# Two modulation vectors of a transformer block: from VectorE row products to TensorE products with one moving column

## The chip, the cores and the metric

The kernel runs on one core of a Trainium2 chip. The metric is the device time of one execution in microseconds (us), lower is better; the figure used is the median of several executions. A profile is taken of one execution, and all rows below come from it.

## What is computed

The kernel runs two transformer blocks over 1024 tokens of width 1024, all in fp32. Only the first steps of the first block matter here. A conditioning vector `c` (1024 numbers) gives six modulation vectors of 1024 numbers each, and the first two of them shift and scale the normalised tokens:

```python
mod = silu(c) @ w_ada + b_ada            # w_ada is 1024 x 6144
shift1, scale1, gate1, shift2, scale2, gate2 = split(mod, 6)
h = rms_norm(x, g_norm1) * (1 + scale1) + shift1
q, k, v, ... = split(h @ w_in)
```

The projection `h @ w_in` is computed in three matrix products per tile, with each fp32 operand split into a high half (rounded to the matrix engine's fast fp32 form) and a low half (the remainder): high x high, high x low, low x high.

## The kernel before

One `Kernel` object holds the tokens in SBUF (`k.x`, in the trace `residual`, eight tiles of 128 tokens by 1024), eight PSUM banks and two slots for projection weights. A stage of the program is a block in which every engine has its own list of instructions, in order; engines meet through semaphores, and a block ends when all its engines have ended. SP (and, for some loads, ACT) issues DMA transfers in the order of its list, and a wait in that list holds back all that stands behind it.

`setup` (lines 130 to 170) makes an identity matrix and two small rows of bias. `first_norm` (lines 218 to 331) is the block that the change rewrites. `project` (line 491 on) is the block after it, called for `lin_T` and `lin_V`; its first call continues the product that `first_norm` begins.

What `first_norm` does, engine by engine:

- SP (line 239): loads `c` broadcast over the 128 partitions, the biases and the gains; then eight token tiles of 512 KB; then the first chunk of the projection weights (`lin.early(sp, "load", 1)`, 1 MB); then 16 rows of `w_ada` transposed, 512 KB each (`mods.load`, line 198), into a ring of six buffers, where each load from the seventh on waits until the row six before it has been summed; then the second weight chunk; then six more rows for the next block.
- DVE (line 298): token statistics, one root for all, then eight normalised tiles `y`. After that, for each of the eight blocks t of 128 features: two products of a row tile with `silu(c)` (`multiply`, line 207, 128x1024), two small column operations of the block before (`columns_of`, line 316), and the low half of the block two before (`lower`, lines 323 to 327: one 128x1024 scale-and-shift, one 128x1024 subtraction).
- ACT (line 256): `silu` of `c`, the root, sixteen copies of transposed tiles from PSUM to `zT`; then per block t two sums over a row tile (`accumulate`, line 212, 128x1024 with an accumulating output), and the high half of the block before (`upper`, line 269).
- PE (line 283): 64 transposes of `y` (128x128), four to a PSUM bank, over eight banks; then `lin.first_products` (line 452 to 467): for each block t, as soon as its low half is there, twelve products of 128x128 weights with 512 moving columns into four banks.
- POOL: the low half of the weight chunks (`lin.lo`, line 407), which needs ACT's high half (`lin.hi`, line 398).

Rows 0 to 15 of the re-ordered `w_ada` belong to the first two vectors, alternating scale and shift; rows 16 to 47 to the other four, which `project` finishes beside its own products (seven rows per weight chunk, `turns`).

Of the kernel before, what the change touches and what calls it, by code (L numbers as in the profile page):

```python
# [24 lines left out]
P = 128  # L25
# [149 lines left out]
class ModulationRows:  # L175
# [3 lines left out]
    def __init__(self, k, c, keep):  # L179
        d = self.d = k.dram  # L180
        self.k, self.n = k, 6 * KT
# [4 lines left out]
        self.bias = k.sb(c, "ada_b", [P, self.n])  # L186
# [15 lines left out]
    def add_one(self, dve):  # L202
        dve.wait_ge(self.small_in, 32)
        for cols in (self.bias[:, 0:2 * KT:2], self.bias[:, 2 * KT:3 * KT], self.bias[:, 4 * KT:6 * KT]):
            dve.tensor_scalar(cols, cols, 1.0, None, ALU.add).then_inc(self.one_added, 1)
# [12 lines left out]
def first_norm(k, mods, lin, hh, hl, hl_at):  # L218
# [3 lines left out]
    with ExitStack() as c:  # L222
        sem = lambda x: k.sem(f"n1_{x}")
        (aggr, aggregated, squared, ms_done, eps_made, std_done, rstd_done, normed, turned, copied, cols_done, hi, shifted, lo) = (
            sem(x) for x in ("aggr", "aggregated", "squared", "ms", "eps_made", "std", "rstd", "normed", "turned", "copied", "cols", "hi",
                             "shifted", "lo"))
# [9 lines left out]
        bank = lambda n: k.bank[n % 8][:, :].rearrange("p (a b) -> p a b", a=4)  # L236
        with nc.Block() as block:
            @block.sync
            def _(sp):
                mods.constants(sp)  # L240
                for i in range(NT):
                    sp.dma_start(k.x[:, i, :], d["x"][i * P:(i + 1) * P, :]).then_inc(x_in[i], 16)
                lin.early(sp, "load", 1)
                for n in range(2 * KT):
                    mods.load(sp, n)
                lin.early(sp, "load", 2)
                for n in range(2 * KT, 2 * KT + mods.RING):
                    mods.load(sp, n)
# [6 lines left out]
            @block.scalar  # L255
            def _(act):
                act.wait_ge(mods.c_in, 16)
                act.activation(mods.crow[:, :], mods.crow[:, :], ACT.Silu).then_inc(mods.c_ready, 1)
                act.wait_ge(eps_made, 1)
                act.wait_ge(ms_done, 1)  # L260
                act.activation(std[:, :], mv[:, :, 1], ACT.Sqrt, bias=eps[:, 0:1]).then_inc(std_done, 1)
                for n in range(2 * NT):
                    i, part = n // 2, n % 2
                    act.wait_ge(turned, n + 1)
                    act.activation(zT[:, part * 4:part * 4 + 4, i * P:(i + 1) * P], bank(n), ACT.Copy).then_inc(copied, 1)
                    if n == 3:
                        lin.early(act, "hi", 1)

                def upper(t):
                    act.wait_ge(cols_done, 2 * t + 2)  # L270
# [12 lines left out]
            def _(pe):  # L283
                for n in range(2 * NT):
                    i, part = n // 2, n % 2
                    pe.wait_ge(normed, i + 1)
                    if n >= 8:
                        pe.wait_ge(copied, n - 7)
                    for j in range(4):
                        t = part * 4 + j  # L290
                        mm = pe.transpose(k.bank[n % 8][:, j * P:(j + 1) * P], y[i % NB][:, t * P:(t + 1) * P],
                                          k.ident[:, :])
                    mm.then_inc(turned, 1)
                pe.wait_ge(copied, 2 * NT)
# [3 lines left out]
            def _(dve):  # L298
# [17 lines left out]
                def columns_of(t):  # L316
                    dve.wait_ge(mods.summed, 2 * t + 2)
                    dve.tensor_scalar(sc[:, t:t + 1], mods.acc[:, 2 * t:2 * t + 1], mods.bias[:, 2 * t:2 * t + 1],
                                      mods.gains[:, t:t + 1], ALU.add, ALU.mult).then_inc(cols_done, 1)
                    dve.tensor_scalar(sh[:, t:t + 1], mods.acc[:, 2 * t + 1:2 * t + 2],  # L320
                                      mods.bias[:, 2 * t + 1:2 * t + 2], None, ALU.add).then_inc(cols_done, 1)
# [169 lines left out]
def project(k, name, lin, dst, bias=None, ahead=None, mods=None, turns=None, mod_rows=None, mod_stored=None):  # L491
# [6 lines left out]
    with ExitStack() as c:  # L498
# [6 lines left out]
        with nc.Block() as block:  # L505
# [70 lines left out]
            def _(pe):  # L576
                def between(ch, b):
                    if mod_rows is not None and ch == 1 and b == 1:
                        pe.wait_ge(final, 2)
                        pe.wait_ge(*lin.at("lin_evac", lin.s0, lin.banks))  # L580
                        pe.transpose(k.bank[4 * lin.s0][0:4 * KT, 0:P], mods.acc[:, 2 * KT:6 * KT], k.ident[:, :])\
# [4 lines left out]
            def _(dve):  # L586
# [3 lines left out]
                def step(c, i, s):  # L590
# [20 lines left out]
                    if mods is not None:  # L611
                        for row in turns[c]:
                            mods.multiply(dve, row)
                        if mod_rows is not None and c == 0:
                            cols = mods.acc[:, 2 * KT:6 * KT]
                            dve.wait_ge(mods.summed, mods.n)
                            dve.tensor_tensor(cols, cols, mods.bias[:, 2 * KT:6 * KT], ALU.add).then_inc(final, 1)
                            cols = mods.acc[:, 4 * KT:5 * KT]
# [2572 lines left out]
def build(nc, d, out):  # L3191
    with ExitStack() as ctx:
# [19 lines left out]
        with ExitStack() as c:  # L3212
            with ExitStack() as c2:
# [10 lines left out]
                with ExitStack() as c3:  # L3224
# [3 lines left out]
                            turns=[range(16 + 7 * ch, 23 + 7 * ch) for ch in range(4)] + [()])  # L3228
                    project(k, "in1V", lin_V, p1V, mods=mods, turns=[range(44, 48), ()], mod_rows=mod2,
# [82 lines left out]
def laid_out(i):  # L3312
# [10 lines left out]
    rows_in_turn = [j * KT + t for t in range(KT) for j in (1, 0)] + list(range(2 * KT, 6 * KT))  # L3323
    return {
        "x": i["x"][0], "c": i["c"].reshape(-1), "w_ada": i["w_ada"][0].T.reshape(6 * KT, P, D)[rows_in_turn],
        "b_ada": i["b_ada"][0].reshape(6 * KT, P)[rows_in_turn].T,
# [36 lines left out]
```

## Time and profile before

| | us |
|---|---|
| median of 3 executions | 3354.96 |
| lowest, highest | 3351.13, 3357.89 |
| the profiled execution, its own time | 3356.41 |
| span of the profiled execution, first to last instruction | 3354.7 |

The profile names an instruction by its engine and line. PE is the matrix engine's multiplication, PEld its weight load, which overlaps PE; DVE the vector engine, ACT the scalar engine, POOL the third elementwise engine, SP the engine that issues most DMA; a "q" behind a name is that engine's queue of instructions. PEclk is the granted clock of the matrix engine as a share of full speed: 1.00 is 2.4 GHz, 0.50 is 1.2 GHz. A matrix product of true fp32 operands appears as two PE and two PEld records, one of operands in the fast fp32 form as one of each.

### The profile page before, as it was taken

Reading aid. Unit: us, or ns where it says so; the run is one execution under the profiler, and the core shown is the slowest. Engines: PE = TensorE matmul, PEld = TensorE weight load, DVE = VectorE, ACT = ScalarE, POOL = GpSimd, SP = SyncE. Lnnn points to the kernel's source line nnn. Section 1 sums busy time; section 2 is a strip of 40 time slices with the busy share of each in tenths; the row PEclk is TensorE's granted clock in tenths of the full one; section 3 lists DMA queues with packets and bytes.
Section 4 is the critical chain, followed back from the end, with each engine's and each line's share of the span. In section 5 each row is a group of like instructions: output and inputs, shape, how many; then the busy total and the mean of one; then the engine's idle time right before and its main releaser. Section 6 shows DMA issues by size and latency. Waiting matters only on the chain. (4 is left out here: it accounts for less than half of the span.)

```text
span 3354.7 us, 41128 instructions
## 1 busy us (share of the span) xinstructions
PE 2950.7 (88%) x16085; PEld 2547.2 (76%) x16085; DVE 1841.1 (55%) x2988; ACT 1034.1 (31%) x1491; POOL 888.9 (26%) x300
## 2 busy tenths in 40 slices
PE   4969998799999999988687288889889899999996
PEld 3869996788888888767566276788679688888885
DVE  7627765555545555571789567854145533333336
ACT  5415443232221222240666255633041211111111
POOL 1213331112332333330224212211111233333333
PEclk9989998799999999989788679999899999999998
DMA  6733323411111111102223222230241111111111
GB/s 225 267 91 70 80 65 129 157 45 39 51 41 60 50 38 63 50 13 83 75 76 120 68 64 57 62 114 26 113 175 46 51 50 50 50 50 50 50 51 50
DMA packets 118966, 256.88 MB, mean 77 GB/s; under 512 B 53748, under 2 KB 75767, under 8 KB 105639
## 3 DMA queue, kind: packets, MB, share of 16 engines
q1 hardware_dynamic: 113799, 237.48, 21.4%
q10 hardware_dynamic: 4320, 14.29, 1.2%
q0 software_dynamic: 704, 3.15, 0.3%
q8 instruction: 97, 1.59, 0.2%
q14 instruction: 46, 0.38, 0.0%
HBM read 210.97 MB, written 47.06 MB: 77 GB/s over the span
## 5 line engine op out<-in xcount | busy, mean ns | idle before, releaser
L1015 PE MATMUL psum<-h_hi,w_hl 128*128 128x512 f32 x2432 | 751.6, 390 | 16.8 <-DVE ffn_relu L1592 12.8
L1004 POOL TENSOR_TENSOR w_hl<-w_raw,w_hl 128x2048 fp32r<-128x2048 f32 x65 | 323.8, 4982 | 859.7 <-ACT w_hl L998 859.7
L1015 PEld LDWEIGHTS psum<-h_hi,w_hl 128*128 128x128 f32 x2432 | 457.0, 188 | 113.8 <-issue 18.3
L1032 PE MATMUL psum<-w_hl,ffn_a_hi 128*128 128x512 f32 x1600 | 494.3, 390 | 6.5 <-DVE residual L1355 6.5
L1015 PE MATMUL psum<-h_lo,w_hl 128*128 128x512 f32 x1216 | 474.1, 390 | 0.0
L449 PE MATMUL psum<-w_hl,h_hi 128*128 128x256 f32 (+1 forms) x2048 | 376.8, 287 | 25.5 <-POOL w_hl L412 14.7
L449 PE MATMUL psum<-h_hi,w_hl 128*128 128x512 f32 (+1 forms) x1088 | 325.6, 383 | 38.8 <-POOL h_lo L2772 18.7
L1032 PEld LDWEIGHTS psum<-w_hl,ffn_a_hi 128*128 128x128 f32 x1600 | 301.3, 188 | 69.6 <-DVE residual L1355 6.9
L449 PEld LDWEIGHTS psum<-w_hl,h_hi 128*128 128x128 f32 x2048 | 325.1, 196 | 26.9 <-POOL w_hl L412 15.3
L998 ACT ACTIVATE w_hl<-w_raw 128x2048 fp32r<-128x2048 f32 x65 | 124.5, 1916 | 688.7 <-PE psum L1032 355.0
L412 POOL TENSOR_TENSOR w_hl<-w_raw,w_hl 128x2048 fp32r<-128x2048 f32 (+1 forms) x39 | 180.6, 4631 | 521.0 <-ACT w_hl L404 521.0
L1032 PE MATMUL psum<-w_hl,ffn_a_lo 128*128 128x512 f32 x800 | 311.9, 390 | 0.0
L449 PE MATMUL psum<-w_hl,h_lo 128*128 128x256 f32 (+1 forms) x1024 | 292.7, 286 | 0.0
L1355 DVE TENSOR_TENSOR residual<-residual,psum 128x512 f32<-128x512 f32 x176 | 120.1, 686 | 275.2 <-PE psum L1032 275.1
L1015 PEld LDWEIGHTS psum<-h_lo,w_hl 128*128 128x128 f32 x1216 | 228.8, 188 | 47.8
L449 PEld LDWEIGHTS psum<-h_hi,w_hl 128*128 128x128 f32 x1088 | 203.6, 193 | 79.2 <-POOL h_lo L2772 19.1
L1601 DVE TENSOR_TENSOR residual<-residual,psum 128x512 f32<-128x512 f32 x256 | 172.6, 685 | 132.3 <-PE psum L1032 132.2
L449 PE MATMUL psum<-h_lo,w_hl 128*128 128x512 f32 (+1 forms) x544 | 207.6, 382 | 0.0
L1592 DVE TENSOR_SCALAR ffn_relu<-psum,ffn_b_up 128x512 f32<-128x512 f32 x64 | 46.5, 749 | 285.0 <-POOL ffn_a_lo L1566 158.2
L449 PEld LDWEIGHTS psum<-w_hl,h_lo 128*128 128x128 f32 x1024 | 200.2, 196 | 0.0
L1342 DVE SCALAR_TENSOR_TENSOR ffn_u<-ffn_raw,ffn_conv,ffn_u 128x1024 f32<-128x1024 f32 x88 | 180.9, 2116 | 0.0
L1032 PEld LDWEIGHTS psum<-w_hl,ffn_a_lo 128*128 128x128 f32 x800 | 150.6, 188 | 31.4
(335 smaller groups left out, 4862.9 us busy)
## 6 DMA issues: line engine op xcount, KB each, us to landing
w_raw<-in_w_up SPq DMA_DIRECT2D x38, 1024.0 KB, 4.7
w_raw<-in_w_down SPq DMA_DIRECT2D x27, 1024.0 KB, 4.9
ada_w<-in_w_ada ACTq DMA_DIRECT2D x26, 512.0 KB, 4.6
w_raw<-in_w_in_T SPq DMA_DIRECT2D x12, 1024.0 KB, 6.9
ada_w<-in_w_ada SPq DMA_DIRECT2D x22, 512.0 KB, 5.0
w_raw<-in_xa_wkv SPq DMA_DIRECT2D x8, 1024.0 KB, 5.5
out_src<-mix SPq DMA_DIRECT2D x16, 512.0 KB, 6.2
w_raw<-in_w_in_G SPq DMA_DIRECT2D x8, 648.0 KB, 5.2
```

What stands on the lines that cost most here:

```text
L412: pool.tensor_tensor(self.k.w_lo[s][:, 0:n], self.k.w_raw[s][:, 0:n], self.k.w_hi[s][:, 0:n].bitcast(F), ALU.subtract)\
L449: mm = pe.matmul(out, lhs, rhs, start=t == 0 and p == 0, stop=t == KT - 1 and p == 2)
L998: act.activation(self.k.w_hi[s][:, :], self.k.w_raw[s][:, :], ACT.Copy)\
L1004: pool.tensor_tensor(self.k.w_lo[s][:, :], self.k.w_raw[s][:, :], self.k.w_hi[s][:, :].bitcast(F), ALU.subtract).then_inc(self.k.wsem["w_r ...
L1015: m = pe.matmul(k.bank[b][:, :], w[:, t * CW + f * P:t * CW + (f + 1) * P], h[:, t, half * 512:half * 512 + 512], start=t == 0 and w is w_ ...
L1032: m = pe.matmul(k.bank[4 + out % 4][:, :], a[f][:, tile * P:(tile + 1) * P], w[:, f * D + half * 512:f * D + half * 512 + 512], start=f == ...
L1342: dve.scalar_tensor_tensor(out=u[s][:, v, :], in0=raw[s][:, v, j:j + S], scalar=co, in1=u[s][:, v, :], op0=ALU.mult, op1=ALU.add)\
L1355: dve.tensor_tensor(k.x[:, tile, cols], k.x[:, tile, cols], k.bank[4 + o % 4][:, :], ALU.add)\
L1592: dve.tensor_scalar(r[:, b % 2, (b // 2) * 512:(b // 2) * 512 + 512], k.bank[b][:, :], bu[:, ds(2 * g + b % 2, 1)], 0.0, ALU.add, ALU.max) ...
L1601: dve.tensor_tensor(xt, xt, k.bank[4 + o % 4][:, :], ALU.add).then_inc(dn_out, 1)
```

## The change

The first two vectors are computed in another way, inside `first_norm` alone:

- `w_ada`'s first 2048 columns are given untransposed, scale first, as eight row tiles of 128 x 2048 (1 MB each). SP loads them into a ring of four buffers that lies where `hh` will be written later; each load from the fifth on waits until PE has used the tile four before it.
- `c` is also loaded as a 128 x 8 tile `ccol` (element by element, first on SP's queue), and ACT takes its `silu`.
- PE multiplies: for each of the eight tiles, sixteen fp32 products with a 128x128 piece of the tile as the stationary operand and one column of `ccol` as the moving operand, adding up in sixteen columns of bank 7. Tiles 0 to 3 come before the transposes, tiles 4 to 7 behind them, and `first_products` after that. The transposes now use seven banks.
- DVE makes both vectors for all blocks at once in three small operations (`columns`), then runs `lower` for the eight blocks; ACT runs `upper` for the eight blocks. The 16 `multiply` and 16 `accumulate` of the first block, and `columns_of`, are gone.
- The token tiles are loaded on ACT's queue. The first weight chunk is issued behind the fourth tile of `w_ada`, the second behind the eighth, the rows for the next block after that.
- `ModulationRows` keeps 32 rows in place of 48; `project` only changes its row numbers.

The core of the diff (renumbering in `project`, `build` and the host's layout left out):

```diff
@@ ModulationRows.constants
+        sp.dma_start(self.ccol[:, :], self.d["c"].rearrange("(a p) -> p a", p=P), allow_slow_non_contiguous=True)\
+          .then_inc(self.c_in, 16)
         sp.dma_start(self.crow[:, :], rows(self.d["c"])).then_inc(self.c_in, 16)
@@ first_norm
+        RING = 4
+        w_in = [sem(f"w_in{s}") for s in range(RING)]
+        w = [k.over(f"n1_w{s}", [P, 2 * D], F, hl_at - 4 * KT * S + 8 * D * s) for s in range(RING)]
+        sums = k.bank[7][:, 0:2 * KT]
@@ sync
-                for i in range(NT):
-                    sp.dma_start(k.x[:, i, :], d["x"][i * P:(i + 1) * P, :]).then_inc(x_in[i], 16)
-                lin.early(sp, "load", 1)
-                for n in range(2 * KT):
-                    mods.load(sp, n)
+                for t in range(KT):
+                    reached(sp, used, t - RING + 1)
+                    sp.dma_start(w[t % RING][:, :], d["w_ada_first"][t * P:(t + 1) * P, :]).then_inc(w_in[t % RING], 16)
+                    if t == 3:
+                        lin.early(sp, "load", 1)
                 lin.early(sp, "load", 2)
-                for n in range(2 * KT, 2 * KT + mods.RING):
+                for n in range(mods.RING):
                     mods.load(sp, n)
@@ scalar
-                act.wait_ge(mods.c_in, 16)
+                for i in range(NT):
+                    act.dma_start(k.x[:, i, :], d["x"][i * P:(i + 1) * P, :]).then_inc(x_in[i], 16)
+                act.wait_ge(mods.c_in, 32)
+                act.activation(mods.ccol[:, :], mods.ccol[:, :], ACT.Silu).then_inc(mods.c_ready, 1)
                 act.activation(mods.crow[:, :], mods.crow[:, :], ACT.Silu).then_inc(mods.c_ready, 1)
...
                 act.wait_ge(copied, 2 * NT)
+                act.wait_ge(cols_done, 3)
                 for t in range(KT):
-                    mods.accumulate(act, 2 * t)
-                    mods.accumulate(act, 2 * t + 1)
-                    if t:
-                        upper(t - 1)
-                upper(KT - 1)
+                    upper(t)
@@ tensor
+                def products(first, end):
+                    for t in range(first, end):
+                        pe.wait_ge(w_in[t % RING], 16 * (t // RING) + 16)
+                        for n in range(2 * KT):
+                            mm = pe.matmul(sums[:, n:n + 1], w[t % RING][:, n * P:(n + 1) * P], mods.ccol[:, t:t + 1],
+                                           start=t == 0 and n == 0, stop=t == KT - 1 and n == 2 * KT - 1)
+                        mm.then_inc(used, 1)
+                pe.wait_ge(mods.c_ready, 1)
+                products(0, KT // 2)
                 for n in range(2 * NT):
                     i, part = n // 2, n % 2
                     pe.wait_ge(normed, i + 1)
-                    if n >= 8:
-                        pe.wait_ge(copied, n - 7)
+                    if n >= 7:
+                        pe.wait_ge(copied, n - 6)
...
+                products(KT // 2, KT)
                 pe.wait_ge(copied, 2 * NT)
                 lin.first_products(pe, lambda t: pe.wait_ge(lo, t + 1))
@@ vector
+                def columns():
+                    dve.wait_ge(used, KT)
+                    dve.wait_ge(mods.one_added, 3)
+                    dve.tensor_tensor(sc[:, :], sums[:, 0:KT], mods.bias[:, 0:KT], ALU.add).then_inc(cols_done, 1)
+                    dve.tensor_tensor(sh[:, :], sums[:, KT:2 * KT], mods.bias[:, KT:2 * KT], ALU.add).then_inc(cols_done, 1)
+                    dve.wait_ge(cols_done, 2)
+                    dve.tensor_tensor(sc[:, :], sc[:, :], mods.gains[:, 0:KT], ALU.mult).then_inc(cols_done, 1)
+                    dve.wait_ge(cols_done, 3)
...
-                dve.wait_ge(mods.c_ready, 1)
-                dve.wait_ge(mods.one_added, 3)
-                for t in range(KT):
-                    mods.multiply(dve, 2 * t)
-                    mods.multiply(dve, 2 * t + 1)
-                    if t:
-                        columns_of(t - 1)
-                    if t > 1:
-                        lower(t - 2)
-                columns_of(KT - 1)
-                lower(KT - 2)
-                lower(KT - 1)
+                columns()
+                for t in range(KT):
+                    lower(t)
+                dve.wait_ge(mods.c_ready, 2)
                 dve.wait_ge(lo, KT)
```

## Rows read from the trace of the kernel before

**Rows 1.** Part 1 of the page: busy time, share of the span, instructions.
```profile
PE 2950.7 (88%) x16085; PEld 2547.2 (76%) x16085; DVE 1841.1 (55%) x2988; ACT 1034.1 (31%) x1491; POOL 888.9 (26%) x300
```

**Rows 2.** By stretch: us, busy PE PEld DVE ACT POOL, PEclk, DMA share, GB/s.
```profile
14.00:20.00 6.00, 0.00 (x0) 0.00 (x0) 5.21 (x11) 0.00 (x0) 0.00 (x0) 1.00 1.03 416
...
28.00:42.00 14.00, 10.25 (x64) 9.78 (x64) 11.50 (x11) 9.97 (x18) 4.53 (x1) 0.99 0.33 132
42.00:50.00 8.00, 0.04 (x1) 0.07 (x1) 7.97 (x12) 7.97 (x15) 0.00 (x0) 0.50 0.67 214
50.00:55.00 5.00, 5.00 (x12) 3.95 (x13) 4.96 (x7) 4.30 (x6) 0.00 (x0) 0.50 0.96 375
...
58.00:82.00 24.00, 17.81 (x75) 13.28 (x73) 19.02 (x26) 14.27 (x18) 5.27 (x1) 1.00 0.59 216
82.00:157.00 75.00, 75.00 (x331) 62.11 (x332) 53.83 (x43) 30.90 (x46) 15.54 (x3) 1.00 0.76 270
```

**Rows 3.** Timeline of `first_norm`: start, length, engine, line, what, [idle before, releaser].
```profile
8.66 0.35 SPq L194 DMA_DIRECT2D ada_c<-in_c  x1
...
10.01 4.09 SPq L242 DMA_DIRECT2D residual<-in_x  x8
...
28.32 3.57 DVE L314 TENSOR_SCALAR n_y<-residual,n_rstd 128x1024 f32<-128x1024 f32 x5
...
29.13 9.16 PE L291 MATMUL psum<-ident,n_y 128*128 128x128 f32 x56 [23.03 <-DVE n_y L314]
...
40.46 1.09 PE L291 MATMUL psum<-ident,n_y 128*128 128x128 f32 x8 [2.17 <-DVE n_y L314]
...
46.45 1.22 ACT L271 ACTIVATE h_hi<-n_zT,n_shift,n_scale 128x1024 fp32r<-128x1024 f32 x1
...
49.96 1.19 PE L462 MATMUL psum<-h_hi,w_hl 128*128 128x512 f32 x2 [8.40 <-DVE h_lo L327]
...
80.74 0.39 PE L462 MATMUL psum<-h_lo,w_hl 128*128 128x512 f32 x1
```

**Rows 4.** Groups of instructions from 40 to 82 us: busy us, mean ns.
```profile
L210 DVE TENSOR_TENSOR ada_w<-ada_w,ada_c 128x1024 f32<-128x1024 f32 x16 | 18.7, 1216 | 0.0
L215 ACT ACTIVATE ada_w<-ada_w 128x1024 f32<-128x1024 f32 x16 | 16.9, 1054 | 4.7 <-DVE ada_w L210 4.6
...
L327 DVE TENSOR_TENSOR h_lo<-n_zT,h_hi 128x1024 fp32r<-128x1024 f32 x8 | 9.8, 1225 | 0.3
...
L325 DVE TENSOR_SCALAR n_zT<-n_zT,n_scale,n_shift 128x1024 f32<-128x1024 f32 x8 | 6.4, 806 | 0.0
...
L318 DVE TENSOR_SCALAR n_scale<-ada_acc,ada_b,ada_g 128x1 f32<-128x1 f32 x8 | 2.1, 266 | 0.0
```

**Rows 5.** Waits from 0 to 82 us: total us, times, longest.
```profile
PEld psum L462 <- DVE h_lo L327: 7.0, 4, 2.0
```

**Rows 6.** Line 2049, fp32 products with two moving columns: ns min/median/max, first and last start.
```profile
L2049 PEld LDWEIGHTS psum<-gla_inchunk,gla_la x32: 190/192/338, 560.9 to 565.3; 128*128 128x128 f32 x32
L2049 PE MATMUL psum<-gla_inchunk,gla_la x32: 168/251/354, 561.4 to 565.4; 128*128 128x2 f32 x32
```

**Rows 7.** Timeline of the weight loads of line 2049.
```profile
561.36 4.30 PEld L2049 LDWEIGHTS psum<-gla_inchunk,gla_la 128*128 128x128 f32 x31 [0.24 <-issue]
```

**Rows 8.** Stretches that line 2049 fills; columns as in rows 2.
```profile
562.00:564.00 2.00, 2.00 (x20) 2.00 (x19) 0.69 (x1) 0.16 (x1) 0.00 (x0) 1.00 1.08 347
564.00:566.00 2.00, 2.00 (x11) 1.98 (x13) 0.00 (x0) 0.20 (x2) 0.00 (x0) 0.51 1.00 395
```

**Rows 9.** Groups of instructions: the program's first matrix products, at 3 to 6 us.
```profile
L153 PE MATMUL psum<-rel_hot,rel 33*8 33x384 f32 x4 | 2.7, 831 | 3.4 <-DMA rel<-in_rel_bias 3.4
```

**Rows 10.** Line 291, the transposes: weight loads, ns min/median/max, first and last start.
```profile
L291 PEld LDWEIGHTS psum<-ident,n_y x64: 139/143/230, 29.1 to 41.2; 128*128 128x128 f32 x64
```

**Rows 11.** DMA issues: count, KB each, us from issue to landing.
```profile
out_s<-in_ln_b SPq DMA_DIRECT2D x2, 4.0 KB, 7.0
...
ada_b<-in_b_ada SPq DMA_DIRECT2D x1, 24.0 KB, 3.2
```

More of the change, by code:

```diff
@@ L185, in __init__ @@
         self.ring = [k.sb(c, f"ada_w{s}", [P, D]) for s in range(self.RING)]
-        self.bias = k.sb(c, "ada_b", [P, self.n])
+        self.bias = k.sb(c, "ada_b", [P, 6 * KT])
+        self.ccol = k.sb(c, "ada_ccol", [P, KT])
         self.gains = k.sb(c, "ada_g", [P, 2 * KT])
@@ L203, in add_one @@
         dve.wait_ge(self.small_in, 32)
-        for cols in (self.bias[:, 0:2 * KT:2], self.bias[:, 2 * KT:3 * KT], self.bias[:, 4 * KT:6 * KT]):
+        for cols in (self.bias[:, 0:KT], self.bias[:, 2 * KT:3 * KT], self.bias[:, 4 * KT:6 * KT]):
             dve.tensor_scalar(cols, cols, 1.0, None, ALU.add).then_inc(self.one_added, 1)
@@ L223, in first_norm @@
         sem = lambda x: k.sem(f"n1_{x}")
-        (aggr, aggregated, squared, ms_done, eps_made, std_done, rstd_done, normed, turned, copied, cols_done, hi, shifted, lo) = (
+        (aggr, aggregated, squared, ms_done, eps_made, std_done, rstd_done, normed, turned, copied, cols_done, hi, shifted, lo,
+         used) = (
             sem(x) for x in ("aggr", "aggregated", "squared", "ms", "eps_made", "std", "rstd", "normed", "turned", "copied", "cols", "hi",
-                             "shifted", "lo"))
+                             "shifted", "lo", "used"))
+        RING = 4
+        w_in = [sem(f"w_in{s}") for s in range(RING)]
+        w = [k.over(f"n1_w{s}", [P, 2 * D], F, hl_at - 4 * KT * S + 8 * D * s) for s in range(RING)]
+        sums = k.bank[7][:, 0:2 * KT]
         x_in = [sem(f"x_in{i}") for i in range(NT)]
@@ L235, in first_norm @@
         sh = k.sb(c, "n1_shift", [P, KT])
-        bank = lambda n: k.bank[n % 8][:, :].rearrange("p (a b) -> p a b", a=4)
+        bank = lambda n: k.bank[n % 7][:, :].rearrange("p (a b) -> p a b", a=4)
         with nc.Block() as block:
@@ L286, in _ @@
                     pe.wait_ge(normed, i + 1)
-                    if n >= 8:
-                        pe.wait_ge(copied, n - 7)
+                    if n >= 7:
+                        pe.wait_ge(copied, n - 6)
                     for j in range(4):
                         t = part * 4 + j
-                        mm = pe.transpose(k.bank[n % 8][:, j * P:(j + 1) * P], y[i % NB][:, t * P:(t + 1) * P],
+                        mm = pe.transpose(k.bank[n % 7][:, j * P:(j + 1) * P], y[i % NB][:, t * P:(t + 1) * P],
                                           k.ident[:, :])
                     mm.then_inc(turned, 1)
+                products(KT // 2, KT)
                 pe.wait_ge(copied, 2 * NT)
@@ L580, in between @@
                         pe.wait_ge(*lin.at("lin_evac", lin.s0, lin.banks))
-                        pe.transpose(k.bank[4 * lin.s0][0:4 * KT, 0:P], mods.acc[:, 2 * KT:6 * KT], k.ident[:, :])\
+                        pe.transpose(k.bank[4 * lin.s0][0:4 * KT, 0:P], mods.acc[:, :], k.ident[:, :])\
                           .then_inc(mod_mm, 1)
@@ L3227, in build @@
                     project(k, "in1T", lin_T, p1T, ahead=lin_V, mods=mods,
-                            turns=[range(16 + 7 * ch, 23 + 7 * ch) for ch in range(4)] + [()])
-                    project(k, "in1V", lin_V, p1V, mods=mods, turns=[range(44, 48), ()], mod_rows=mod2,
+                            turns=[range(7 * ch, 7 * ch + 7) for ch in range(4)] + [()])
+                    project(k, "in1V", lin_V, p1V, mods=mods, turns=[range(28, 32), ()], mod_rows=mod2,
                             mod_stored=mod_stored)
@@ L3322, in laid_out @@
     conv = np.concatenate([i["w_conv"][0], i["b_conv"]], 0).reshape(4, 2, NF1, P)
-    rows_in_turn = [j * KT + t for t in range(KT) for j in (1, 0)] + list(range(2 * KT, 6 * KT))
+    turns = [KT + t for t in range(KT)] + [t for t in range(KT)] + list(range(2 * KT, 6 * KT))
     return {
-        "x": i["x"][0], "c": i["c"].reshape(-1), "w_ada": i["w_ada"][0].T.reshape(6 * KT, P, D)[rows_in_turn],
-        "b_ada": i["b_ada"][0].reshape(6 * KT, P)[rows_in_turn].T,
+        "x": i["x"][0], "c": i["c"].reshape(-1), "w_ada": i["w_ada"][0].T.reshape(6 * KT, P, D)[2 * KT:],
+        "w_ada_first": np.concatenate([i["w_ada"][0][:, D:2 * D], i["w_ada"][0][:, 0:D]], 1),
+        "b_ada": i["b_ada"][0].reshape(6 * KT, P)[turns].T,
         "g_norms": columns(np.concatenate([i["g_norm1"][0], i["g_norm2"][0]])),
```

13 lines of the change are left out of this document (3 added, 10 removed).

## The prediction

> **What bounds the kernel now.** The page comes first [rows 1]: PE is busy for 88% of the span, so what counts in a stage is when PE can start and how long it is held. The table of stretches [rows 2] shows the first 157 us. From 82 us on PE has no gap; whatever delays the end of `first_norm` delays the rest one for one. Before that PE stands idle to 29 us, transposes until about 42, is idle to 50, multiplies at half clock to about 55 and then at full clock with gaps until 81. The timeline [rows 3] dates the marks: transposes from 29.13 to 40.46 + 1.09 = 41.55, first product at 49.96, last one ending at 80.74 + 0.39 = 81.13. The groups [rows 4] say what DVE and ACT do from 40 to 82 us: DVE 16 row products of 1.216 us (18.7 us), ACT 16 sums of 1.054 us. The waits [rows 5] say what that costs PE once it has begun: only 7.0 us. So 18.7 and 16.9 us of work leave, but what they hold up is the 8.4 us between 41.55 and 49.96 and these 7.0 us: at most 15.4 us, if what replaces them cost nothing.
>
> **The price of one new product.** It has a 128x128 fp32 weight and one moving column. The nearest row is line 2049: the same weight, two columns, every weight used once [rows 6]. 32 records stand for its 16 products, so each product is two records of load and multiplication, and the loads run back to back [rows 7]: from 561.36 to the last start at 565.3 there are 30 steps in 3.94 us. The granted clock is 1.00 up to 564 and 0.51 behind it [rows 8], and the longest load is 338 ns against 190. With a step twice as long at half clock, 2.64 us at full and 1.30 us at half clock make 30 steps if a step takes (2.64 + 0.65)/30 = 0.110 us at full and 0.219 us at half clock. One product is then 0.22 or 0.44 us, a tile of sixteen 3.5 or 7.0 us, four tiles 14.0 or 28.1 us. As bounds for four tiles I keep 14.0 us (full clock all along) and 128 x 0.338 = 43.3 us (no load overlaps anything).
>
> **Which clock.** I take half speed. In [rows 8] PE is busy 2.00 of 2.00 us with two-column products, and in that very stream the clock falls; what held it up before were products with 512 columns. At the start the engine is slow as well: 384 columns take 831 ns at 3 to 6 us [rows 9], while 512 columns run at 75/331 = 0.227 us a product at full clock [rows 2], and the first transposes at 29 us still have loads of 230 ns, the later ones 139 [rows 10]. The 1.00 that [rows 2] give before 42 us fits none of these durations.
>
> **Part by part.**
> (1) Loads. `ccol` goes first on SP's queue: a 4 KB load of single elements lands after 7.0 us, one of 24 KB in rows after 3.2 [rows 11], so it adds some 3.8 us ahead of `c`, the biases and the tiles. The queue starts at 8.66 [rows 3], so `ccol` lands at 15.7. Behind it lie `c` (0.52 MB) and tile 0 (1.05 MB). One queue alone already moves 416 GB/s [rows 2], so a second queue adds no rate; tokens and tiles share it, 208 GB/s each: 1.57/0.208 = 7.6 us, tile 0 at 23.3. Bounds: 15.7 if `ccol` delays nobody and SP has the whole rate (8.66 + 3.2 + 3.8), 26.4 if all tokens (4.19 MB, 10.1 us) go first. I take 23.3, the even split.
> (2) First four tiles. At 7.0 us a tile PE is slower than the loads (1.05/0.208 = 5.0 us a tile): 23.3 + 28.1 = 51.4. The tokens have landed by about 30 and `y` is ready long before.
> (3) Transposes. PE works in order, so they wait for (2): start 51.4 in place of 29.13, which is +22.3. I keep their 12.4 us (DVE, ACT's copies, the first chunk's halves on ACT and POOL all move along): end 63.8. A PSUM bank fewer costs nothing, as ACT's copy stays about one group behind.
> (4) Last four tiles. They landed meanwhile. 28.1 us, less 2.6 us because the transposes may leave the clock up and line 2049 kept it for 2.6 us: 25.5, to 89.3.
> (5) `columns`: three small DVE operations at 0.266 us [rows 4], 0.8 us: 90.1. Queued behind them are all `lower` on DVE and all `upper` on ACT, which both wait. Then `upper` to the first product as before, 49.96 - 46.45 = 3.5 us: 93.6.
> (6) `first_products` took 81.13 - 49.96 = 31.2 us. The 7.0 us of waits go, since `lower` needs 0.806 + 1.225 = 2.0 us a block [rows 4] and PE 12 x 0.227 = 2.7; the slow start stays (5.0 us for 12 products [rows 2]). 24.2 us: end at 117.8.
> (7) Moved at no cost. The eight token loads on ACT's queue (8 x 0.51 = 4.1 us [rows 3]) end near 12.8, before `ccol` lets `silu` begin; without that cover they would add up to 4.1 us to (1). The first weight chunk, now behind tile 3, lands near 35 and is needed near 55. The second chunk, behind tile 7's wait, is split on ACT and POOL after `upper`, near 108, before PE's end; if later, PE waits for it in `project`. The six rows for `project` are issued after 51.4 and not needed before 117.
>
> The sum is 117.8 - 81.13 = +36.7 us. On the profiled execution's 3356.41 us that is 3393.1; the median of the runs lies 1.45 us lower, so I predict **3391.6 us**.
>
> **The rivals.**
> Full clock: the one-column stream itself keeps or raises the clock. Tiles then cost 3.5 us and loads bind: 8.9 MB (tokens, `c`, four tiles) at 416 GB/s are in by about 33, the first half ends at 36.5, transposes at 48.9, the second half at 62.9, first product at 67.2, end at 89 to 91: about +9, **3364 us**. For it: PE is called busy all the time, and transposes, with 128 columns, did raise the clock [rows 10]. Against it: [rows 8]. The Trainium skill, page "TensorE: Matmul & The Clock Gate", section "LDWEIGHTS (loading the stationary operand)", puts a load at its columns over 1.2 GHz with no word of the granted clock, 107 ns for 128; by that 128 loads are 13.7 us, which is this rival's price. The trace disagrees: the same load takes 190 and 338 ns.
> No overlap: each record costs the 338 ns of its load. 43.3 in place of 28.1 us, twice: about +67, **3422 us**. Against it: [rows 7] have a step every 0.131 us.
> Faster: loads hide behind other work and a product costs little more than its one column, while the tokens keep their rate, so that transposes still start at 29.13. The end is then 41.55 + H + 0.8 + 3.5 + 24.2 = 70.1 + H for a second half of H; with H near zero 3344 us. It decides below H = 11.0 us (0.17 us a product), and for more than 0.2% (6.7 us) below 4.3 us, 0.07 us a product. Against it: 0.22 us is the best that any row shows.
>
> **How the numbers follow.** A difference of 0.2% is about what a measurement of this kernel can tell from none. Half clock 0.85, full clock 0.09, no overlap 0.04, faster 0.02. Inside the forecast the arrival of tile 0 moves the time by -7.6 to +3.1, the clock behind the transposes by up to 2.6 either way, the transposes by 1.5, the step by 3: 3378 to 3401. I stretch the low end towards the full clock, to 3374, which also takes in half clock for one half and something better for the other. Slower by over 0.2%: 0.95 (the full-clock case can fall short of it); within 0.2%: 0.03; faster: 0.02.
>
> **What would show it.** In the profile after: products of the new line in pairs of records, 0.22 us apart, PEclk 0.50 or loads of 338 ns in them; transposes beginning near 51 and not 29; first product near 94 and almost no wait of PE on `lower`; the last one near 118; from there on the old kernel, shifted. Wrong would be: loads of 190 ns all through the one-column stretches, transposes that begin before 40, or a second half under 20 us. If tile 0 lands far from 23, step (1) is mis-sized.

## The result, and the profile after

Six executions of the changed kernel have a median of 3386.87 us (3379.8 to 3393.98); six of the kernel before 3350.65 us (3346.59 to 3357.89). The ratio is 1.0107 (95% interval 1.0094 to 1.0119): slower by 36.2 us of medians, where +36.7 was worked out. The profiled execution took 3386.83 us.

Against [rows 1] PE has gained 256 instructions (128 products, two records each) and 45.7 us of busy time; DVE has lost 18.0 us and ACT 17.1 us.

```profile
PE 2996.4 (89%) x16341; PEld 2596.3 (77%) x16341; DVE 1823.1 (54%) x2959; ACT 1017.0 (30%) x1460; POOL 889.5 (26%) x300
```

The timeline of `first_norm`, read as [rows 3]; PE's lines give the marks by which the experiments are compared.

```profile
22.47 27.44 PE L295 MATMUL psum<-ada_ccol,n_w 128*128 128x1 f32 x128 [16.54 <-DMA n_w<-in_w_ada_first]
...
34.00 1.29 DVE L95 BATCH_NORM_STATS2 x_stats<-residual 128x6 f32<-128x512 f32 x2 [2.17 <-DMA residual<-in_x]
...
37.88 2.74 DVE L331 TENSOR_SCALAR n_y<-residual,n_rstd 128x1024 f32<-128x1024 f32 x4
...
49.77 8.96 PE L307 MATMUL psum<-ident,n_y 128*128 128x128 f32 x56
...
55.94 4.53 POOL L423 TENSOR_TENSOR w_hl<-w_raw,w_hl 128x2048 fp32r<-128x2048 f32 x1 [47.36 <-ACT w_hl L415]
56.15 4.87 DVE L331 TENSOR_SCALAR n_y<-residual,n_rstd 128x1024 f32<-128x1024 f32 x1 [0.23 <-PE psum L307]
61.08 1.09 PE L307 MATMUL psum<-ident,n_y 128*128 128x128 f32 x8 [2.35 <-DVE n_y L331]
62.01 27.27 PE L295 MATMUL psum<-ada_ccol,n_w 128*128 128x1 f32 x128
89.84 9.17 ACT L281 ACTIVATE h_hi<-n_zT,n_shift,n_scale 128x1024 fp32r<-128x1024 f32 x8 [26.99 <-DVE n_scale L339]
93.41 1.19 PE L473 MATMUL psum<-h_hi,w_hl 128*128 128x512 f32 x2 [4.13 <-DVE h_lo L346]
...
118.93 0.70 PE L460 MATMUL psum<-h_hi,w_hl 128*128 128x512 f32 x2 [0.58 <-PEq L245]
```

The reader is to see that PE begins earlier than before (22.47 against 29.13) and is held for 27.44 us by 64 products with one column each, so that the transposes begin at 49.77 in place of 29.13. Behind them PE is held a second time, 27.27 us. Then comes `upper`, and the first product of the projection at 93.41 in place of 49.96. `project` begins at 118.93; before it began at 81.95, so the stage ends 37.0 us later.

The waits say the same from the other side: DVE and ACT, which were the busy engines here, now stand idle for one long wait. PE's five waits for `lower` (the first line, from the kernel before: 13.8 us, of which 8.4 ahead of the first product) are one of 4.1, ahead of the first product; the later ones are gone.

```profile
PE psum L462 <- DVE h_lo L327: 13.8, 5, 8.4
```

```profile
DVE n_scale L336 <- PE psum L295: 28.3, 1, 28.3
ACT h_hi L281 <- DVE n_scale L339: 27.0, 1, 27.0
...
PE psum L473 <- DVE h_lo L346: 4.1, 1, 4.1
```

The weight loads of the new line by themselves, in the form of [rows 6], and two stretches that it fills, in that of [rows 2]:

```profile
L295 PEld LDWEIGHTS psum<-ada_ccol,n_w x256: 190/333/338, 22.4 to 88.9; 128*128 128x128 f32 x128
```

```profile
23.00:28.00 5.00, 5.00 (x25) 5.00 (x25) 4.27 (x10) 0.00 (x0) 0.00 (x0) 1.00 1.02 427
...
68.00:73.00 5.00, 5.00 (x25) 5.00 (x25) 0.00 (x0) 0.00 (x0) 0.00 (x0) 0.50 0.00 0
```

Both stretches hold 25 loads in 5 us, and the median load is 333 ns of 338 at most: half clock nearly throughout. PEclk says 1.00 for the first stretch and 0.50 for the second, with the same number of instructions; it can't be trusted before its first change.

The two profiled spans differ by only 30.1 us (3384.8 and 3354.7), not by 37. The shift is still +37 far behind the stage: the transposes of line 1159 (1170 after) begin at 1473.97 before and at 1511.30 after. The last chain, in the second block, starts at 2627.15 before and 2656.91 after: +29.8. What lies between is the same code, and it varies by itself: from `project`'s first product to the end of the span the twelve profiles of this study have 3259 to 3273 us, with no order by what was edited. So a profile dates a mark within `first_norm` far better than a time of 3350 us can, and the experiments are read by the marks first and by the medians second.

### The profile page after: what moved, and what is told of

Its sections match the earlier page's. It is cut to its first block and busy times, and to the rows that moved or that the text cites. A ratio compares the mean times of both kernels' runs of the same rounds, so it can differ in the third digit from the quotient of the medians.

```text
span 3384.8 us, 41577 instructions
## 1 busy us (share of the span) xinstructions
PE 2996.4 (89%) x16341; PEld 2596.3 (77%) x16341; DVE 1823.1 (54%) x2959; ACT 1017.0 (30%) x1460; POOL 889.5 (26%) x300
## 5 line engine op out<-in xcount | busy, mean ns | idle before, releaser
L460 PE MATMUL psum<-w_hl,h_hi 128*128 128x256 f32 (+1 forms) x2048 | 376.3, 287 | 25.5 <-POOL w_hl L423 14.8
L460 PEld LDWEIGHTS psum<-w_hl,h_hi 128*128 128x128 f32 x2048 | 324.7, 195 | 26.9 <-POOL w_hl L423 15.4
```

The costliest lines, as they stand in the source:

```text
L460: mm = pe.matmul(out, lhs, rhs, start=t == 0 and p == 0, stop=t == KT - 1 and p == 2)
```

## The experiments

My theory: the change costs what PE is held by 128 stationary loads of fp32 at half clock, and the rest of the stage moves along. Rivals: the transposes, or the late tokens, or the tiles' loads set the end; one moving column, not the load, is what costs; and the half clock is only a matter of what stood ahead of the stream. "Marks" are, in order, the first new product, the start of the transposes, the start of the second half of the products, the first product of the projection, and `project`'s first product. After has 22.47, 49.77, 62.01, 93.41 and 118.93.

**Fewer products in the second half.**

```diff
-                        for n in range(2 * KT):
+                        for n in range(count):
...
-                products(KT // 2, KT)
+                products(KT // 2, KT, 1)
```

> Tiles 4 to 7 keep one of their sixteen products each (the sums lack the rest). If the second half of the products lies wholly on PE's path, 60 products of 0.426 us go: the first product of line 473 comes 25.6 us earlier than in the changed kernel (93.4 to 67.8) and the time is about 3361, ratio to before 1.003. Rival, the loads of tiles 4 to 7 hold PE instead (the last is issued at 50 us): less than half of that, ratio above 1.006.

Marks 22.39, 49.68, 58.47, 64.89, 89.66; 3358.8 us, ratio 1.003 (1.0017 to 1.0042).

```profile
49.68 8.95 PE L307 MATMUL psum<-ident,n_y 128*128 128x128 f32 x64
58.47 0.95 PE L295 MATMUL psum<-ada_ccol,n_w 128*128 128x1 f32 x8
64.89 1.19 PE L473 MATMUL psum<-h_hi,w_hl 128*128 128x512 f32 x2 [5.48 <-DVE h_lo L346]
```

What is taken out of the second half leaves the stage's end one for one: the second half lost 26.3 us and began 3.5 us sooner, the first wait on `lower` grew by 1.3 us, and the first projection product came 28.5 us sooner (25.6 expected), `project` 29.3 us. Nothing else took its place. The four products left took 0.95 us, 0.24 each: here they ran at full clock, right behind transposes without a gap. The changed kernel has such a gap (2.35 us ahead of the last eight transposes, above), though up to there its code is the same; step (4) below comes back to it.

**Two products in place of sixteen in each tile**, with eight moving columns each.

```diff
-                        for n in range(2 * KT):
-                            mm = pe.matmul(sums[:, n:n + 1], w[t % RING][:, n * P:(n + 1) * P], mods.ccol[:, t:t + 1],
+                        for n in range(2):
+                            mm = pe.matmul(sums[:, n * KT:(n + 1) * KT], w[t % RING][:, n * P:(n + 1) * P], mods.ccol[:, :],
```

> Each tile keeps two products, of eight moving columns (the sums are not the vectors). It asks what the new design is worth with its products almost free. Expected: transposes from about 39 us, held by the late tokens (the fourth tile and the last tokens land at 34 to 38), first product of line 473 at 58 to 59, end of first_norm near 83, so still no gain over the kernel before: ratio 1.000, plus or minus 0.002. Rival, that the products alone were the fault: the 15 us which the removed VectorE and ScalarE work held back come free, ratio 0.9955.

Marks 22.37, 38.70, 48.06, 54.27, 78.24; 3348.26 us, ratio 0.9995 (0.9983 to 1.0006).

```profile
38.70 9.53 PE L307 MATMUL psum<-ident,n_y 128*128 128x128 f32 x64 [4.24 <-DVE n_y L331]
48.06 1.85 PE L295 MATMUL psum<-ada_ccol,n_w 128*128 128x8 f32 x16
```

This is what the design could give at best with its loads as they are: products nearly free, and `project` only 3.7 us sooner than before, too little to measure. The transposes now wait for `y`, 9.6 us later than before, because tokens and tiles share one rate, as the experiment with the queues alone shows. Both parts of the change's cost are seen at once: the products (+40.7 us between this kernel and after) and, under them, the loads.

**The same number of products at another price**: the upper two bytes of each number read as bf16, a step of two elements.

```diff
-mm = pe.matmul(sums[:, n:n + 1], w[t % RING][:, n * P:(n + 1) * P], mods.ccol[:, t:t + 1],
+mm = pe.matmul(sums[:, n:n + 1], w[t % RING][:, :].bitcast(BF)[:, 2 * n * P + 1:2 * (n + 1) * P:2], mods.ccol[:, :].bitcast(BF)[:, 2 * t + 1:2 * t + 2],
```

> The products take the upper two bytes of each fp32 number as bf16 (cut operands), so each is one record of load and multiplication in place of two. If the price is the weight load, record by record, a product falls from 0.426 to 0.21 us or below at half clock: second half 13.6 us or less, first half bound by the loads to about 38, first product of line 473 at 69 or earlier, ratio 1.003 or less. Rival, a fixed price for each product whatever the passes: second half stays at 27 us, ratio 1.010.

Marks 22.27, 38.55, 50.81, 56.80, 81.47; 3350.55 us, ratio 0.9998 (0.9988 to 1.0008).

```profile
22.27 0.57 PE L295 MATMUL psum<-ada_ccol,n_w 128*128 128x1 bf16 x16 [16.25 <-DMA n_w<-in_w_ada_first]
...
50.81 1.85 PE L295 MATMUL psum<-ada_ccol,n_w 128*128 128x1 bf16 x64
```

One microsecond of this second half (us, busy PE, PEclk, DMA share, GB/s):

```profile
51.00:52.00 1.00, 1.00 (x44) 0.50 1.00 410
```

64 products with the same tiles, the same shapes and the same one column take 1.85 us (29 ns each) where fp32 takes 27.27 (426 ns). The factor is fifteen, and none of it is the clock, which is 0.50 in both. So neither the number of products nor the one column is what costs; the two fp32 records of each product are. The number of columns does not show either: at full clock a record took 0.12 us with one column (0.95 us for 8, with the second half cut) and with eight (1.85 us for 16, two products a tile). What in such a record costs, its load or its multiplication, no run parts. The Trainium skill, page "TensorE: Matmul & The Clock Gate", section "Weight-path perf modes — Fast Weight Load (FWL) and DoubleRow", says that a fast weight load is on for 128 columns of weights unless they are fp32. The runs agree in direction: a recorded load took 96 to 118 ns here and 190 to 338 in fp32 (medians 104 and 333, both at half clock). Even at this price the time is only that of the kernel before, since the transposes wait for `y` as in the experiment above.

**More work on PE**: a bf16 product of 256 columns between every two products.

```diff
+                            if n:
+                                pe.matmul(k.bank[7][:, 256:512], fill[:, 0:P], fill[:, 0:256], start=False, stop=False)
```

> Between every two one-column products stands one bf16 product of 256 columns into an unused part of the bank, so PE has more work. If the one-column stream falls to half clock because so few columns pass, the filler raises the clock: a pair of product and filler takes 0.34 us at full clock, a half of the products 22 us in place of 27.3, first product near 83 to 87, ratio 1.008 or less, with more work done. Rival, the clock has nothing to do with the columns: a pair takes 0.64 to 0.67 us, a half 42 us, first product near 122, ratio 1.020.

Marks 22.25, 51.14, 60.44, 80.42, 105.89; 3372.1 us, ratio 1.007 (1.0047 to 1.0092). The weight loads of the vectors' products in the form of [rows 6], first half and second half, and a stretch of the second half: us, busy PE, PEclk, DMA share, GB/s.

```profile
L300 PEld LDWEIGHTS psum<-ada_ccol,n_w x128: 285/333/333, 22.2 to 50.9; 128*128 128x128 f32 x128
...
L300 PEld LDWEIGHTS psum<-ada_ccol,n_w x128: 187/190/192, 60.3 to 76.0; 128*128 128x128 f32 x128
```

```profile
65.00:68.00 3.00, 3.00 (x39) 1.00 0.21 79
```

In the second half a pair (filler and product) takes 0.249 us at a granted 1.00, and the half 15.9 us: more work, 11.4 us less time than after's 27.27. Not all of that is the filler's: the transposes had no gap here and left the clock up, and with tiles first (below) that alone gives 22.78 us, so some 4.5 us go with the missing gap and 6.9 with the filler. In the first half the same pairs take 0.455 us for 28.9 us on end. The filled stream keeps a clock that the transposes left up, and does not raise one that was down, as I had expected it to; the ratio came out within the forecast by the second half alone. So it is the half clock that sets the price of the second half.

**A warm start**: 50 dense bf16 products of 512 columns while PE waits for the first tile.

```diff
+                pe.wait_ge(fill_made, 1)
+                for _ in range(50):
+                    pe.matmul(k.bank[0][:, :], fill[:, 0:P], fill[:, :], start=True, stop=True)
                 pe.wait_ge(mods.c_ready, 1)
```

> 50 bf16 products of 512 columns run on PE from 9 to about 22 us, in its idle time, so that the granted clock is full when the one-column products begin. If their stream does not hold the clock, it is lost within some 3 us and the first half of the products ends 1 to 3 us earlier than 49.8, ratio 1.010. Rival, the stream holds a clock that it is given: a tile takes 3.5 us, the loads bind, the first half ends at 38 to 40, ratio 1.007.

Marks 22.53, 46.98, 59.22, 90.13, 114.56; 3377.78 us, ratio 1.0085 (1.0072 to 1.0099). Stretches of PE: us, busy PE, PEclk, DMA share, GB/s.

```profile
22.50:25.00 2.50, 2.47 (x23) 1.00 1.02 426
25.00:26.00 1.00, 1.00 (x10) 0.83 1.02 422
26.00:27.00 1.00, 1.00 (x6) 0.50 1.01 422
...
50.00:53.00 3.00, 3.00 (x16) 0.51 0.98 407
53.00:56.00 3.00, 3.00 (x29) 1.00 1.02 419
```

Given full clock, the one-column stream lost it some 3 us after its start although PE was busy 1.00 of every 1.00 us. A warm start is worth 2.85 us of the first half, as expected. Two more readings: the stretch at half clock is now recorded as 0.50, with the same step as after's, which settles that after's first half ran at 0.50 too; and the transposes, which begin at 0.50, raise the clock by 53 us.

**The order of the loads, both ways.** Tokens ahead on SP's queue, or behind tile 3 there:

```diff
-                for i in range(NT):
-                    act.dma_start(k.x[:, i, :], d["x"][i * P:(i + 1) * P, :]).then_inc(x_in[i], 16)
...
+                for i in range(NT):
+                    sp.dma_start(k.x[:, i, :], d["x"][i * P:(i + 1) * P, :]).then_inc(x_in[i], 16)
```

> The tokens go back to SP's queue, ahead of the tiles of w_ada; ACT's queue loads nothing. The first tile then lands behind 4.2 MB of tokens, at about 25.5 in place of 22.5 us; as PE is held by the products from the first tile on, all marks move 3 us later, ratio 1.0116. Rival, the late tokens hold the transposes: they start earlier than 49.8 and the ratio falls to 1.008 or less.

> All on SP's queue, the tokens behind tile 3. The first tile lands at 16.5 to 17 us in place of 22.5; the tokens are all in by 33, the normalised tiles by 40, before PE asks for them at 44. All marks from the first product on move 5.5 us earlier, ratio 1.009. Rival, the tokens bind: transposes start no earlier than 49, ratio 1.0107.

Tokens first: marks 27.50, 54.80, 67.05, 98.07, 122.37; 3388.36 us, 1.0106 (1.009 to 1.0121). Tiles first: 17.43, 44.72, 53.86, 80.77, 105.94; 3378.58 us, 1.0093 (1.0077 to 1.0108).

```profile
27.50 27.44 PE L295 MATMUL psum<-ada_ccol,n_w 128*128 128x1 f32 x128 [21.48 <-DMA n_w<-in_w_ada_first]
29.66 2.74 DVE L331 TENSOR_SCALAR n_y<-residual,n_rstd 128x1024 f32<-128x1024 f32 x4
```

```profile
17.43 27.44 PE L295 MATMUL psum<-ada_ccol,n_w 128*128 128x1 f32 x128 [11.41 <-DMA n_w<-in_w_ada_first]
44.72 9.30 PE L307 MATMUL psum<-ident,n_y 128*128 128x128 f32 x64
53.86 22.78 PE L295 MATMUL psum<-ada_ccol,n_w 128*128 128x1 f32 x128
```

The tile is what binds, not the tokens: with tokens first `y` is begun at 29.66 and waits until 54.80 for PE. The first half is 27.44 us long in all three orders, and moves with tile 0 by +5.0 us (3 were expected) and -5.0 us. With tiles first there is more: the transposes have no gap (9.3 us for 64 in place of 12.24), the clock is still up behind them, and the second half takes 22.78 us. In stretches of PE, with the columns of the warm start:

```profile
57.00:58.00 1.00, 1.00 (x11) 1.00 1.06 422
58.00:59.00 1.00, 1.00 (x10) 0.92 0.96 381
59.00:60.00 1.00, 1.00 (x6) 0.50 0.13 49
```

Full until nearly 59, 5 us into the stream, then half: 11 instructions a microsecond become 6. These are the few microseconds at full clock that I had counted on for the change itself; they come with transposes without a gap. `project` begins 13.0 us sooner than in the changed kernel, the median is only 8.3 us lower: in this profile the code behind the stage took 3270.3 us, against 3265.9.

**The queues alone**, in the kernel before.

```diff
-                for i in range(NT):
-                    sp.dma_start(k.x[:, i, :], d["x"][i * P:(i + 1) * P, :]).then_inc(x_in[i], 16)
...
+                for i in range(NT):
+                    act.dma_start(k.x[:, i, :], d["x"][i * P:(i + 1) * P, :]).then_inc(x_in[i], 16)
```

> The kernel before with one part of the change alone: its tokens on ACT's queue, the w_ada rows and the first weight chunk on SP's. If the two queues share one rate, the last tokens land at 29 to 31 us in place of 25, the transposes start 4 to 6 us later and so does all that follows: ratio 1.0015. Rival, a second queue brings rate of its own: tokens land as before or earlier, ratio 1.000 or less.

Ratio 1.002 (1.0011 to 1.003), 3358.33 us: the transposes begin at 36.79 (29.13 before), the first projection product is at 57.71 (49.96), `project` at 89.70 (81.95).

```profile
36.79 8.89 PE L291 MATMUL psum<-ident,n_y 128*128 128x128 f32 x56 [30.78 <-DVE n_y L314]
...
57.71 1.19 PE L462 MATMUL psum<-h_hi,w_hl 128*128 128x512 f32 x2 [8.32 <-DVE h_lo L327]
```

In the old design the second queue alone costs 7.7 us: the `w_ada` rows and the weight chunk, which stood behind the tokens on SP's queue, now go beside them and take half the rate (from 22 to 30 us each queue moved 1.64 MB). A second queue brought no rate, and the cost is above the 4 to 6 us that I expected. In the change the later tokens are hidden, since PE is busy till 49.77; what the tokens take from tile 0 is not (5.0 us, by tiles first).

**Warm start and filler together**, and **tiles first with both, six tiles ahead of the transposes**: a search for a version that beats both kernels.

> Both helps together: 50 dense products before the first tile and a 256-column bf16 product between every two one-column products. The filled stream kept a full clock in one run (0.249 us a pair) but did not raise it from half in 29 us of another. If it only matters which clock it starts from, the first half now runs at full too: 22.4 + 64 x 0.25 = 38.4 in place of 51, transposes from about 39, line 473's first product at 66 to 69, first_norm over at 92 to 94, ratio 1.0035. Rival, the first half stays slow for another reason (its place beside the loads): it ends near 50, ratio 1.006.

> The best order that these runs suggest, with nothing left out: tiles 0 to 3 ahead of the tokens on SP's queue, a warmed clock (27 dense products), filled products, six tiles before the transposes and two behind. Expected: first product of the vectors at 17.4, tile 4 in at 36, transposes from 41 to 43, line 473's first product at 64 to 66, first_norm over near 89: better than the changed kernel by 30 us, still 7 us behind the kernel before, ratio 1.002. Rival, that the design can win once the clock is full: first_norm over before 82, ratio below 1.000.

The first took 3364.83 us, 1.0047 (1.003 to 1.0063), first projection product at 73.52, `project` at 98.83; the second 3370.21 us, 1.0061 (1.0044 to 1.0078), 77.31 and 101.36. Both first products come later than expected, by over 4 and over 11 us; the first run ends between its forecast and its rival, and the second run's rival, a win over the kernel before, falls. Stretches of PE, the same columns, of the first kernel and then of the second:

```profile
30.50:31.00 0.50, 0.39 (x6) 1.00 1.01 426
31.00:31.50 0.50, 0.50 (x8) 0.98 1.05 442
31.50:32.00 0.50, 0.50 (x6) 0.50 0.94 393
```

```profile
32.00:35.00 3.00, 1.69 (x21) 1.00 1.05 429
35.00:38.00 3.00, 0.00 (x0) 0.67 0.99 412
...
44.00:47.00 3.00, 3.00 (x22) 0.50 1.02 431
```

At full clock the filled products are faster than the tiles arrive. In the first kernel PE then stands still for a tenth of a microsecond between two tiles, and within a microsecond the granted clock is 0.50, where the filled stream stays. In the second kernel tile 4 stands behind the tokens, PE stands still until about 41, and tiles 4 and 5 run at half clock. So the loads bind as soon as the products are cheap, and none of the versions tried that keep the fp32 products beat the kernel before.

## Why the prediction was right

**Price of a product and clock: right.** 27.44 us span 128 records, a step of 0.213 us; from line 2049 I had 0.219. The first half ended at 49.77 (51.4 predicted). The rival without overlap (43.3 us) and the one at full clock (14.0) both fall with that number. The full-clock rival, which had in its favour that PE is called busy all the time, falls with the warm start above: busy 1.00, and the clock falls all the same. Of my grounds for a slow start [rows 9] was weak: 831 ns is the length of a record and 0.227 us a step between records, in another number form; the loads of [rows 10] and the warm start carry it. On the rule of the Trainium skill that was weighed there (a load is its columns over 1.2 GHz), the loads of 333 ns side with the trace of before, not with the 107 ns of the page "TensorE: Matmul & The Clock Gate", section "LDWEIGHTS (loading the stationary operand)"; only the bf16 loads of the third experiment come near that figure (median 104 ns).

**Step (1), loads: right within 1 us, in part by luck.** Tile 0 let PE begin at 22.47 (23.3), by errors that cancel. `ccol` landed after 4.8 us, not 7.0, some 2.4 us sooner than reckoned. The biases and gains, which the sum has at nothing, were in at 18.63, 2.9 us behind `c`. And the two queues shared one rate, but not by halves. The queues from 14 to 18 us and from 22 to 32 us (q1 is SP's, q10 ACT's; packets, MB, share of the 16 DMA engines):

```profile
q10 hardware_dynamic: 342, 1.26, 79.5%
q1 hardware_dynamic: 347, 0.29, 22.5%
```

```profile
q1 hardware_dynamic: 381, 2.85, 67.4%
q10 hardware_dynamic: 381, 1.40, 34.2%
```

Each time both queues move about as many packets, and not as many bytes. While SP's queue moves the biases, in small pieces, it gets a fifth of the rate; once it has tiles, with rows of 8 KB against the tokens' 4 KB, it gets two thirds. So a tile took 3.7 us and not 5.0 (with two products a tile PE begins the first four at 22.37, 25.99, 29.72 and 33.43), and the last tokens landed near 34, not 30. That cost nothing: `y` was begun at 37.88 and waited for PE. That a second queue adds no rate is shown by the queues alone (+7.7 us, with rows of 4 KB on both and 1.64 MB each) and by the 427 GB/s of the stretch above. The upper bound of 26.4 us is 8.66 + 3.8 + 10.1 + 3.8 as I make it out, and lacks the 3.2 us to landing that the lower bound has; with the tokens first PE began at 27.50.

**Steps (2) and (3): right.** Transposes took 12.24 us (12.4), up to 62.01. The figure holds a gap that the same code also ran without: with the second half cut the transposes took 8.8 us.

**Step (4): one term wrong.** I took 2.6 us off the second half because the transposes might leave the clock up. They didn't: the half took 27.27 us and not 25.5, though each step was a little shorter than reckoned. In the stretches of PE (us, busy PE, PEclk, DMA share, GB/s):

```profile
62.00:62.50 0.50, 0.50 (x6) 0.55 0.96 393
62.50:63.00 0.50, 0.50 (x4) 0.50 1.03 418
```

The clock fell just as the half began. What PE did before is in the timeline: 2.35 us without work up to 61.08, because DVE's last `y` took 4.87 us in place of 0.75, while POOL split a weight chunk (55.94 to 60.47). That gap was in the rows of before as well ([rows 3]: 2.17 us ahead of the last eight transposes); I kept it in the length of the transposes and did not ask what it does to the clock behind them. Whether it comes is not settled by the edit. With the second half cut, which is the same code up to the end of the transposes, the last `y` ends at 55.47 and POOL's split begins at 55.49:

```profile
52.97 2.50 DVE L331 TENSOR_SCALAR n_y<-residual,n_rstd 128x1024 f32<-128x1024 f32 x3 [0.55 <-PE psum L307]
55.49 4.53 POOL L423 TENSOR_TENSOR w_hl<-w_raw,w_hl 128x2048 fp32r<-128x2048 f32 x1 [46.67 <-ACT w_hl L415]
```

With tiles first `y` is under way already when the split begins. In both there is no gap, and the clock is up behind the transposes. All twelve profiles part in this way. In six (before, after, bf16, warm start, tokens first, the queues alone) the split begins first, PE stands still for 2.1 to 2.4 us ahead of the last eight transposes, and the clock is down 0.8 to 1.5 us after PE goes on; in the other six `y` is first, there is no gap, and the clock is still up when the transposes end. What goes with it is how soon the clock rose within the transposes, to be seen in their loads (some 230 ns, then 140): 5.3 to 6.2 us after the first load in the six with a gap, 3.0 to 4.9 us in the six without. In the changed kernel's profile it was 5.7 us, with the second half cut 3.0, with the same code; why, no run shows. So the change alone does not settle whether the 2.6 us are there to be taken, and one profile of each kernel can't say how often they are. Without the gap the stage would end some 8 us sooner, an estimate from 3.5 us (transposes, second half cut) and 4.5 us (27.27 against the 22.78 of tiles first); the sum had the gap in one term and left what it costs out of the other.

On such stalls the Trainium skill, page "SBUF — State Buffer", section "Who interferes with whom", has a rule: VectorE in a two-port mode and GpSimd contend for one pair of ports, and whichever operation issues second waits for the whole of the first. The traces fit it in both orders: where the split began first (six profiles), `y` ended 0.55 or 0.56 us after the split; where `y` was under way (five), the split ended 4.39 to 4.41 us after `y`, and by itself it takes 4.53. Which mode the operation has, no row shows, and a split begun one `y` later was not tried by itself.

**Steps (5) and (6): right.** The columns took 0.5 us (0.8), the first projection product came at 93.41 (93.6), and the last one ended at 118.35 (117.8); `lower` held PE back once only, for 4.1 us at the start. The 7.0 us of waits that I took off are the row of the weight loads [rows 5]; PE's own row has 13.8 - 8.4 = 5.4 us behind the first product. The products took 24.94 us, where 24.2 was the sum with the one and 25.8 with the other. The errors cancel in part: -1.8 us up to the end of the transposes, +1.8 in the second half, -0.2 up to the first projection product, +0.7 in those products.

**Step (7): right, with one surprise.** POOL's second chunk stretched one `lower` from 0.81 to 5.10 us at 101.11. PE did not wait for it, because it was still on earlier blocks at 2.7 us each.

The sum was +36.7, the stage's end moved by +37.2 (81.13 to 118.35), and the medians differ by 36.2. Of the 4.7 us between the predicted time and the median, 4.3 are the kernel before, whose six runs have a lower median than the three shown ahead. The four swings of the range add up to 3376.9 and 3401.8, not to 3378 and 3401; nothing hangs on it.

## What to carry to other kernels

A matrix-vector product with the matrix as stationary operand is priced by its records of load and multiplication, two for each fp32 product here, and not by its one column; look for a line of the old profile that uses each weight once, and take its step at the clock that such a stream keeps. Ask of any work put on the bounding engine what it holds up behind it: here 54.7 us of loads went ahead of work that DVE and ACT had done in the shadow of 15.4 us of waits at most. A short gap on PE costs more than its length where a thin stream follows that doesn't raise the clock again: here some 4.5 us for a gap of 2.35. And a sum that comes out to the microsecond can still hold errors that cancel: look at its marks one by one.

## What the runs showed of the hardware that I had not expected

- The fall from fp32 to bf16 in price per product: 426 ns at half clock, 240 ns for the four at full clock; 29 ns in bf16 at half clock, with a step of two elements in the weights.
- The same filled stream ran 28.9 us at half clock without raising it and 15.9 us at full clock without losing it. In the run with a warm start it lost the full clock after 9 us, within a microsecond of a stop of about 0.1 us; whether the stop did it stays open.
- PEclk reads 1.00 up to its first change even where loads of 333 ns and a step of 0.213 us show half clock.
- One fp32 scale operation of DVE that meets POOL's split takes 4.6 to 5.1 us in place of 0.75 to 0.81; where DVE is first, it is the split that ends late.
- Two busy DMA queues moved equal numbers of packets (381 each from 22 to 32 us), so that the one with rows of 8 KB had two thirds of the 425 GB/s and the one with 4 KB a third.
